# Latent attention of a two-block model on one core: six score banks in place of four, last queries normed inside the units

**Profile.** One profiled execution on the slowest core, in us unless ns is written; L12 is line 12 of the kernel. 1 busy time (PEld: TensorE's weight loads), 2 busy tenths in 40 slices (PEclk: granted clock), 3 DMA queues, 4 the chain that ended last, 5 costly groups with the idle time before them and its releaser, 6 DMA issues.

```text
span 2108.3 us, 38227 instructions
## 1 busy us (share of the span) xinstructions
PE 2043.8 (97%) x16508; PEld 1991.7 (94%) x16508; DVE 1432.3 (68%) x2157; ACT 1041.9 (49%) x1626; POOL 146.6 (7%) x230
## 2 busy tenths in 40 slices
PE   8999999999998999999999999889999999999999
PEld 7999999999997999999999998679999999999999
DVE  5787558886745698887787778647667555655554
ACT  5564445455544544564454446545445444554443
POOL 0005001110000011101101110200000000000000
PEclk9999999999999999999999999999999999999999
DMA  6441158884532588868878885225775555443553
GB/s 248 160 146 55 64 197 311 304 293 167 206 110 83 196 314 306 307 221 310 311 261 290 308 301 176 105 101 196 255 261 178 180 183 185 158 150 145 183 186 132
DMA packets 74387, 434.39 MB, mean 206 GB/s; under 512 B 8419, under 2 KB 8435, under 8 KB 34156
## 3 DMA queue, kind: packets, MB, share of 16 engines
q1 hardware_dynamic: 46460, 329.69, 42.9%
q0 software_dynamic: 27472, 100.69, 14.4%
q10 hardware_dynamic: 288, 1.57, 0.2%
HBM read 430.86 MB, written 1.06 MB: 205 GB/s over the span
## 4 chain that ended last, share of the span: by engine, by line
PE 87%; DVE 8%; ACT 2%; DMA 1%; issue 1%; SPq 0%; ACTq 0%; DVEq 0%
PE WRK L522 58%; PE ACC L522 28%; DVE low L1903 3%; DMA raw<-in_weights 1%; DVE AR L1925 1%; DVE PROJ L2066 1%; ACT high L1270 1%; DVE XL L1920 0%; DVE MRING L1973 0%; ACT AR L1772 0%; DVE X L1959 0%; ACT PROJ L1270 0%; DVE SIDE L2171 0%; ACT AR L1672 0%; DVE tiny L2351 0%
## 5 line engine op out<-in xcount | busy, mean ns | idle before, releaser
L522 PE MATMUL WRK<-XH,high 128*128 128x256 f32 x3312 | 952.3, 288 | 28.6 <-DVE XL L1920 27.9
L522 PE MATMUL WRK<-XL,high 128*128 128x256 f32 x3312 | 942.6, 285 | 0.0
L522 PE MATMUL WRK<-XH,low 128*128 128x256 f32 x3312 | 942.5, 285 | 0.0
L1903 DVE TENSOR_TENSOR low<-raw,high 128x1024 fp32r<-128x1024 f32 x618 | 729.1, 1222 | 284.8 <-ACT high L1270 284.2
L1270 ACT ACTIVATE high<-raw 128x1024 fp32r<-128x1024 f32 x618 | 617.7, 1048 | 258.4 <-DMA raw<-in_weights 170.8
L522 PEld LDWEIGHTS WRK<-XH,high 128*128 128x128 f32 x3312 | 641.5, 194 | 38.1 <-issue 27.0
L522 PEld LDWEIGHTS WRK<-XL,high 128*128 128x128 f32 x3312 | 641.8, 194 | 1.6 <-issue 1.2
L522 PEld LDWEIGHTS WRK<-XH,low 128*128 128x128 f32 x3312 | 641.2, 194 | 0.0
L522 PE MATMUL ACC<-HIDH,high 128*128 128x256 f32 x1232 | 351.0, 285 | 1.1 <-DVE HIDL L1987 1.1
L522 PE MATMUL ACC<-HIDH,low 128*128 128x256 f32 x1232 | 348.6, 283 | 0.0
L522 PE MATMUL ACC<-HIDL,high 128*128 128x256 f32 x1232 | 348.6, 283 | 0.0
(11 more groups left out here) (308 smaller groups left out, 1719.6 us busy)
## 6 DMA issues: line engine op xcount, KB each, us to landing
raw<-in_weights SPq DMA_DIRECT2D x309, 1024.0 KB, 5.0
MRING<-in_wmod POOLq DMA_DIRECT2D x184, 512.0 KB, 5.1
cst<-in_cst SPq DMA_DIRECT2D x1, 1536.0 KB, 16.2
PROJ<-bias_line POOLq DMA_DIRECT2D x1, 1536.0 KB, 8.2
SIDE<-in_mem SPq DMA_DIRECT2D x4, 256.0 KB, 4.0
X<-in_x SPq DMA_DIRECT2D x1, 1024.0 KB, 11.4
SIDE<-in_mem POOLq DMA_DIRECT2D x1, 1024.0 KB, 5.3
SIDE<-in_ctx ACTq DMA_DIRECT2D x1, 1024.0 KB, 8.5
```

Of the source, the lines that this page charges most:

```text
L522: return te.matmul(out, lhsT, rhs, start=start, stop=stop, **kw)
L1903: last = ve.tensor_tensor(m.low[:, n % RAW, cols], m.raw[:, n % RAW, cols], m.high[:, n % HIGH, cols].bitcast(F32), ALU.subtract)
```

**Timings so far.**

| what | before |
|---|---|
| time, median of 3 runs | 2113.8 us (2110.26 to 2117.03) |
| the profiled execution's own time | 2109.58 us |
| its span in the profile | 2108.3 us |
| TensorE matmul busy | 2043.8 us (97%) |
| VectorE busy | 1432.3 us (68%) |
| ScalarE busy | 1041.9 us (49%) |
| GpSimd busy | 146.6 us (7%) |
| granted TensorE clock, mean | 0.986 |
| chain that ended last, by engine | PE 87%, DVE 8%, ACT 2%, DMA 1%, issue 1% |

**Computes.**

```python
def project_a(h, w_in, qk_g):
    z = h @ w_in                       # 1024 x 1280: 512 q, 128 k, 128 v, 512 pool
    q = rms_norm_2(z[..., :ATTN_WIDTH].reshape(b, n, N_Q_HEADS, HEAD_DIM_2), qk_g[0])
    k = rms_norm_2(z[..., ATTN_WIDTH:ATTN_WIDTH + KV_WIDTH].reshape(b, n, N_KV_HEADS, HEAD_DIM_2), qk_g[1])
...
def gqa_attend(q, k, v):
    qg = q.reshape(b, nq, N_KV_HEADS, Q_GROUP, HEAD_DIM_2)
    sc = jnp.einsum('bqhgd,bkhd->bhgqk', qg, k, preferred_element_type=jnp.float32) * ATTN_SCALE
    pr = jax.nn.softmax(sc, axis=-1).astype(v.dtype)
    return jnp.einsum('bhgqk,bkhd->bqhgd', pr, v).reshape(b, nq, ATTN_WIDTH)
...
def multiscale_pool(p, pool_w, pool_scale):
    for gi, w in enumerate(POOL_WINDOWS):     # 2, 4, 8, 16
        mean = (csg[:, hi] - csg[:, lo]) / (hi - lo).astype(jnp.float32)[None, :, None]
        outs.append((mean - pf[..., sl]).astype(p.dtype) @ pool_w[gi])
    return jnp.concatenate(outs, axis=-1) * pool_scale
...
            q, k, v, p = project_a(h, w_in_a[e], qk_norm_g[e])
            q = apply_axial_rope(q, rope_tabs)
            k = apply_axial_rope(k, rope_tabs)
            attn = latent_attention(q, k, v, kc, vc)
            x = x + m[:, :, 5] * combine_a(attn, p, pool_w[e], pool_scale[e], w_out_a[e])
```

**Modification.** The scores and turned tiles go round six banks, four of `WRK` and two of `ACC`, and the wait of the scores for copied banks is dropped. The columns of `in_a` are ordered anew: queries 1 stand last, as slot 5 (two blocks); values and the pool's blocks come one slot sooner, and slot 4 is the one with a single block. The norm and rotation sums of queries 1 (`query_norm(1)`) leave the projection and stand behind the scores of pair 1; VectorE's `queries(1)` follows its second pair, and ScalarE's root follows unit 1. The pool's windows begin once slot 4 is copied. Its products come in two halves behind pairs 3 and 4 (one bank, `ACC` 3), and their scaling on VectorE behind units 6 and 8.

```diff
@@ -470,8 +470,10 @@
         self.turn = m.MIX[:, 8:12, :].rearrange("p b t -> p (b t)")
 
         self.key_sums = [m.ACC[:, g, :] for g in range(2)]
-        self.query_sums = [m.WRK[:, 3, :], m.ACC[:, 0, :]]
-        self.key_turned, self.query_turned = m.ACC[:, 2, :], [m.ACC[:, 3, :], m.ACC[:, 1, :]]
+        self.query_sums = [m.WRK[:, 3, :], m.ACC[:, 2, :]]
+        self.key_turned, self.query_turned = m.ACC[:, 2, :], [m.ACC[:, 3, :], m.ACC[:, 3, :]]
+
+        self.ring = [m.WRK[:, i, :] for i in range(4)] + [m.ACC[:, i, :] for i in range(2)]
 
         self.units = [(g, 2 * pair + h, a) for g in range(2) for pair in range(2) for a in range(TT2) for h in range(2)]
 
@@ -1124,7 +1126,8 @@
             def run():
                 te.wait_ge(s.head_squared, n + 2)
                 if n:
-                    te.wait_ge(s.head_rooted, 2)
+                    te.wait_ge(s.vt_out, 3)
+                    te.wait_ge(s.rope_done, 2)
                 mm(w.query_sums[n], m.c("half"), w.two(w.query_squares, n)).then_inc(s.head_summed, 1)
                 for b in range(2):
                     last = mm(w.query_turned[n][:, b * S:(b + 1) * S], w.rope[0], m.PROJ[:, 2 * n + b, :])
@@ -1132,7 +1135,7 @@
             return run
 
         def turn_values():
-            te.wait_ge(s.copied, a + 4)
+            te.wait_ge(s.copied, a + 3)
             te.wait_ge(s.rope_done, 1)
             for kt in range(4):
                 last = te.transpose(w.key_turned[:, kt * P:(kt + 1) * P], w.VT[:, kt * P:(kt + 1) * P], ident)
@@ -1141,8 +1144,8 @@
         def bank_free(u):
             return None if u == 0 else (s.copied, ac + u) if u < 3 else (s.copied, a + u - 2)
 
-        project(SLOTS["in_a"], bank_free, "attn", ring=2, together=False, blocks=lambda u: (0, 1) if u < 5 else (0,),
-                beside={1: key_norm, 2: query_norm(0), 3: query_norm(1), 4: turn_values})
+        project(SLOTS["in_a"], bank_free, "attn", ring=2, together=False, blocks=lambda u: (0,) if u == 4 else (0, 1),
+                beside={1: key_norm, 2: query_norm(0), 4: turn_values})
 
         base, units = UNITS["latent"][0], len(w.units)
 
@@ -1151,12 +1154,12 @@
             part, block = w.part(g, h)
             if n in (0, 8):
                 te.wait_ge(s.rope_done, 2 + n // 8)
-            mm(m.WRK[:, n % 4, :], m.PROJ[part, block, half * P:(half + 1) * P], w.KK[part, g, :]).then_inc(s.scored, 1)
+            mm(w.ring[n % 6], m.PROJ[part, block, half * P:(half + 1) * P], w.KK[part, g, :]).then_inc(s.scored, 1)
 
         def turn(n):
             te.wait_ge(s.shared, base + n + 1)
             for kt in range(4):
-                last = te.transpose(m.WRK[:, n % 4, kt * P:(kt + 1) * P], w.prob(m, n)[:, kt * P:(kt + 1) * P], ident)
+                last = te.transpose(w.ring[n % 6][:, kt * P:(kt + 1) * P], w.prob(m, n)[:, kt * P:(kt + 1) * P], ident)
             last.then_inc(s.turned, 1)
 
         def values(j):
@@ -1171,33 +1174,36 @@
             if j in (3, 7):
                 last.then_inc(s.valued_out, 1)
 
-        def pool_weights():
+        def pool_weights(half):
             te.wait_ge(s.pooled, 1)
-            for g in range(4):
-                last = mm(m.ACC[:, g // 2, (g % 2) * S:(g % 2 + 1) * S], m.s("pool_w")[:, g * P:(g + 1) * P],
-                          w.pooled[:, g, :])
+            if half:
+                te.wait_ge(s.heads_out, 2)
+            for i in range(2):
+                g = 2 * half + i
+                last = mm(m.ACC[:, 3, i * S:(i + 1) * S], m.s("pool_w")[:, g * P:(g + 1) * P], w.pooled[:, g, :])
             last.then_inc(s.pool_out, 1)
 
         te.wait_ge(s.copied, a + 6)
-        te.wait_ge(s.head_rooted, 4)
+        te.wait_ge(s.head_rooted, 3)
         pairs = units // 2
         for j in range(pairs + 1):
             if j < pairs:
-                if j >= 2:
-                    te.wait_ge(s.turned_copied, base + 2 * j - 2)
                 scores(2 * j)
                 scores(2 * j + 1)
+            if j == 1:
+                query_norm(1)()
             if j:
                 turn(2 * j - 2)
                 turn(2 * j - 1)
             if j == 2:
-                te.wait_ge(s.vt_out, 3)
+                te.wait_ge(s.head_rooted, 4)
             if j >= 2:
                 values(j - 2)
+            if j in (3, 4):
+                te.wait_ge(s.rope_done, 3)
+                pool_weights(j - 3)
             if j == 5:
-                te.wait_ge(s.rope_done, 3)
-                pool_weights()
-        te.wait_ge(s.heads_out, 2)
+                te.wait_ge(s.heads_out, 3)
         te.wait_ge(s.latent_out, 1)
         open_sums(range(3))
         add_out("out_a", 0, 8, range(6))
@@ -1722,7 +1728,7 @@
             ac.activation(heads(w.key_squares, 2), w.KK, ACT.Square).then_inc(s.head_squared, 1)
 
         def query_squares(n):
-            ac.wait_ge(s.copied, COPIED["in_a"][0] + n + 2)
+            ac.wait_ge(s.copied, COPIED["in_a"][0] + (2, 6)[n])
             ac.activation(heads(w.two(w.query_squares, n), 2), w.queries(m, n), ACT.Square).then_inc(s.head_squared, 1)
 
         def root(sums, out):
@@ -1740,12 +1746,8 @@
                 for g in range(2):
                     root(w.key_sums[g], w.two(w.key_root, g))
             if u == 3:
-                query_squares(1)
                 ac.wait_ge(s.head_summed, 2)
                 root(w.query_sums[0], w.two(w.query_root, 0))
-            if u == 4:
-                ac.wait_ge(s.head_summed, 3)
-                root(w.query_sums[1], w.two(w.query_root, 1))
             if u == 5:
                 ac.wait_ge(s.vt, 3)
                 copy(w.vtok.rearrange("p k d -> p (k d)"), w.key_turned).then_inc(s.vt_out, 1)
@@ -1753,39 +1755,43 @@
             sums = bank(2 + u)
             if u == 0:
                 last = copy(w.KK[:, :, S:2 * S], sums)
-            elif u < 3:
-                last = copy(w.queries(m, u - 1), sums)
-            elif u == 3:
+            elif u == 2:
                 copy(w.VT[:, S:2 * S], sums[:, 0, :])
                 last = copy(w.pool[:, 0, :], sums[:, 1, :])
+            elif u == 3:
+                last = copy(w.pool[:, 1:3, :], sums)
             elif u == 4:
-                last = copy(w.pool[:, 1:3, :], sums)
+                last = copy(w.pool[:, 3, :], sums[:, 0, :])
             else:
-                last = copy(w.pool[:, 3, :], sums[:, 0, :])
+                last = copy(w.queries(m, u // 4), sums)
             last.then_inc(s.copied, 1)
+        query_squares(1)
 
         base, units = UNITS["latent"][0], len(w.units)
 
         def weigh(n):
             least, total = w.stats(m, n)
             ac.wait_ge(s.maxed, base + n + 1)
-            ac.activation(w.prob(m, n), m.WRK[:, n % 4, :], ACT.Exp, bias=least, scale=-1.0, accum_out=total
+            ac.activation(w.prob(m, n), w.ring[n % 6], ACT.Exp, bias=least, scale=-1.0, accum_out=total
                           ).then_inc(s.weighted, 1)
 
         def turned(n):
             ac.wait_ge(s.turned, base + n + 1)
-            copy(w.turned(m, n), m.WRK[:, n % 4, :].rearrange("p (k q) -> p k q", k=4)).then_inc(s.turned_copied, 1)
+            copy(w.turned(m, n), w.ring[n % 6].rearrange("p (k q) -> p k q", k=4)).then_inc(s.turned_copied, 1)
 
         for n in range(units + 2):
             if n < units:
                 weigh(n)
             if n >= 2:
                 turned(n - 2)
-            if n == 12:
+            if n == 1:
+                ac.wait_ge(s.head_summed, 3)
+                root(w.query_sums[1], w.two(w.query_root, 1))
+            if n == 13:
                 ac.wait_ge(s.valued_out, 3)
                 copy(m.MIX[:, 0:2, :], heads(m.ACC[:, 2, :], 2)).then_inc(s.latent_out, 1)
             if n == 14:
-                ac.wait_ge(s.heads_out, 2)
+                ac.wait_ge(s.heads_out, 3)
                 mix_high(0, 8, w.mixed(m, 0))
                 mix_high(1, 8, w.mixed(m, 1))
         ac.wait_ge(s.latent_out, 1)
@@ -2444,14 +2450,14 @@
                 gains()
             if u == 3:
                 keys()
-            if u in (4, 5):
-                queries(u - 4)
+            if u == 4:
+                queries(0)
 
         base, units = UNITS["latent"][0], len(w.units)
 
         def least(n):
             ve.wait_ge(s.scored, base + n + 1)
-            ve.tensor_reduce(w.stats(m, n)[0], m.WRK[:, n % 4, :], AX_X, ALU.min).then_inc(s.maxed, 1)
+            ve.tensor_reduce(w.stats(m, n)[0], w.ring[n % 6], AX_X, ALU.min).then_inc(s.maxed, 1)
 
         def share(n):
             _, total = w.stats(m, n)
@@ -2465,11 +2471,15 @@
             least(n + 1)
             share(n)
             share(n + 1)
-            if n == 10:
-                ve.wait_ge(s.pool_out, 1)
-                for g in range(4):
-                    last = ve.tensor_scalar(m.MIX[:, 4 + g, :], m.ACC[:, g // 2, (g % 2) * S:(g % 2 + 1) * S],
-                                            m.v("pool_scale", g, 1), None, ALU.mult)
```

(14 more changed lines are left out.)

**After the run.** The edit hardly moved the run time (-0.26%).

| | before | after |
|---|---|---|
| median of 20 runs | 2114.45 us (2106.09 to 2119.66) | 2108.7 us (2105.36 to 2114.0) |
| ratio to before | | 0.9974, 95% interval 0.9965 to 0.9983 |
| the profiled execution's own time | 2109.58 us | 2110.25 us |

A forecast was written before the change was run, and what follows sets the result against it. The units were taken as bound by a round trip between engines, then by VectorE's own 3.4 us a pair, with TensorE the bound outside. 7.5 + 1.5 - 0.5 = 8.5 us, from 2113.8 to 2105.3 us, range 2099 to 2111.5.

The forecast's parts named there:

- The case held likelier: Whole kernel: faster by over 0.3%, chance 0.67, against 0.29 for within 0.3% and 0.04 for slower.
- the bank term: Units: six banks have the next pair's scores ready before VectorE asks; 1 us for each of seven to eight pairs, 7.5 us.
- The norm taken out of the projection: Norm of queries 1 moves from projection to units, where TensorE idles: 1.5 us less, and the units start sooner.
- Moves counted as nothing: VectorE's rotation of queries 1, pool products and scalings only move within the units and are not removed: counted as nothing.
- the dip that was forecast: Units, rotation behind pair 1: TensorE idles some 3 us, then at half clock needs about 6 us a pair.
- The 0.5 us taken off: Units: allowance for TensorE's lower clock after idling, only 0.5 us because the kernel before had such a stretch too.
- The rival built on the clock: Units: low clock through five pairs instead of two, TensorE at 6 us a pair; near 2114 or 2116 us; no own chance.
- TensorE outside the units: Outside the units TensorE is busy without a gap, so a microsecond taken from projection or units should reach the end.

**Why the prediction was right in its direction and too high in its size.**

The forecast was 8.5 us less, by a sum of 7.5 us for the banks, 1.5 us for the norm of the last queries taken out of the projection, and 0.5 us off for the clock. Measured was a ratio of 0.9974, about 5.5 us, inside the range given (2099 to 2111.5 us; 2108.7 us measured), and 4.93 us by the traces from the projection to the last share. The case held likelier, faster by over 0.3%, was not the one met: 0.26% is within 0.3%.

**The cause of the measured gain: the banks.** With four banks put back in the changed kernel the last share came 3.84 us later, and the time was 2114.09 us, a ratio of 0.9994 to before (0.9985 to 1.0003), so the timed gain was gone. VectorE's row extremes waited 5.7 us for scores in the kernel before, 3.9 us in the changed kernel with four banks, and 0.2 us with six. A plain pair fell from 4.36 to 3.29 us (forecast: 3.4 us). The mechanism was the one forecast: the scores waited for ScalarE to copy an earlier turned tile, and behind that wait lay VectorE's own order of extremes and shares.

**The step that failed: the bank term, forecast as 7.5 us for seven to eight pairs, measured as 3.84 us.** It took about 1 us, the idle time of a plain pair (0.98 us), for nearly all pairs. The wait totals of the kernel before put it near 5.7 us at most, in five pairs; the first two pairs never wait, and where the pool scalings stand VectorE is busy meanwhile. In the changed order with four banks only three pairs had a wait left to remove, 1.48, 1.04 and 0.98 us, since the rotation of queries 1 stands ahead of pair 2 and one half of the pool scalings of 0.88 us ahead of pairs 4 and 5. These three waits are 3.50 of the 3.84 us. The plan filled the gaps of the round trip and removed the round trip as well; the same gap can be gained only once.

**The norm taken out of the projection: forecast as 1.5 us, which came for the first scores and wasn't shown for the end.** The scores begin 1.50 us sooner after the change (23.94 against 25.44 us behind a common split). But VectorE's first extreme waited for them in neither kernel: it stood straight behind the rotation of queries 1 before and straight behind a weight split after, and came 2.06 us sooner. What all the moves together bring, with four banks kept, is 1.09 us at the last share.

**Moves counted as nothing: nearly right, and one cost overlooked.** The forecast took VectorE to run at its own pace once scores are ready. It didn't look at what runs on GpSimd beside it. With the pool windows left out, the changed kernel's last share came 3.28 us sooner (ratio to before 0.996), the old kernel's only 1.86 us sooner (ratio 0.999). The reason can be read from the instructions: beside the windows VectorE's work grew by about 2.3 us before (a rotation step 1.34 in place of 0.69 us, shares 1.50, 0.88 and 0.71 in place of 0.49 us), and by about 5.5 us after (the last weight split of the projection alone 5.49 in place of 2.35 us, a rotation step 1.34 in place of 0.69 us, shares 1.93, 0.69 and 0.60 in place of 0.49 us), of which 1.89 us would have been spent waiting for scores. Started one slot later the windows cost the same: the split fell from 5.49 to 2.35 us, shares and rotation grew, and the last share moved by 0.07 us. Without windows in either kernel the change brings 6.35 us at the last share, with them 4.93 us, so 1.42 us went to GpSimd.

**The clock: the dip that was forecast came, but the mean rose.** The 0.5 us taken off stood for a lower clock behind the rotation of queries 1. There TensorE waited 2.18 and 0.50 us, its granted clock was 0.57 from 1362.94 to 1366.94, 16 products took 1.98 us in place of 1.09 us, and VectorE then waited 0.95 us for the first pool half. But over the units the granted clock rose from 0.84 to 0.96. Before, it was 0.50 (1.2 GHz) from 1354 to 1362, behind a wait of TensorE of 3.82 us; after the change no wait of the first two pairs is longer than 1.83 us, and the clock stayed at 1.00 (2.4 GHz) from 1346 to 1362. Which of the two kernels pays more for its dips, and so whether the 0.5 us had the right sign, no run separates. The rival built on the clock, a low clock through five pairs, didn't come.

Of the 3.84 us of the banks the clock carries little. With four banks it was 0.50 ahead of pair 2 too, and the extremes of pair 2 began at the same distance as with six (37.44 and 37.43 us). At pair 3 it was 0.57, and the wait of 1.48 us there is 0.50 us longer than the 0.98 us of a plain pair; so 0.5 us is an estimate, from these rows, of the most that is the clock's.

**TensorE outside the units.** The forecast called it busy there without a gap. In the kernel before it was busy for 14.78 and 16.80 of two stretches of 20 us behind the units (1400 to 1440). The conclusion drawn from it, that a microsecond taken from the stage reaches the end, agrees with the runs all the same: 4.93 us in the stage, about 5.5 us in the time.

**What one profile can't show.** The spans of the two profiled executions are 2108.3 and 2108.9 us although the stage is 4.93 us shorter: 3.37 us of it went right behind the units, where the granted clock in two stretches of 20 us was 0.92 and 0.99 in the execution of before and 0.83 in that of after. The gain had to be read by the distance between two instructions of the stage, or from many runs.

**What to carry to other kernels.**

What a wait per round is worth is bounded by the sum of the waits that the trace shows, not by the wait of one round times the rounds: take the total of the wait view as about the most (here three waits of 3.50 us gave 3.84 us), and strike out the rounds in which other moved work already fills it. When a change makes an engine the one that sets the pace, look at what slows that engine's instructions, here GpSimd beside VectorE. And moving such a collision doesn't remove it if it meets the same engine in the next stretch.

**What the runs showed of the hardware.**

In these traces VectorE's instructions that read from SBUF alone took up to two to four times as long while GpSimd's copy and arithmetic ran, and GpSimd's own grew too; those that read PSUM kept their time. GpSimd after the change:

```profile
1340.90 1.01 POOL L2629 MEMSET PROJ<- 128x1088 f32 x1
1341.97 1.49 POOL L2631 COPY AR<-PROJ 128x1024 f32<-128x1024 f32 x1
...
1345.94 2.40 POOL L2635 TENSOR_TENSOR AR<-PROJ 128x810 f32<-128x810 f32 x1
1348.41 1.95 POOL L2637 TENSOR_TENSOR PROJ<-AR 128x536 f32<-128x536 f32 x1
```

The split (`low<-raw,high`, 128x1024 twice) took 5.49 us beside these and 2.35 us without them; a share (`AR<-AR`, 128x512) took 1.93 us and 0.49 us. The extremes, which read PSUM, took 1.28 us in both kernels (1.27 us beside a GpSimd addition where the windows start one slot later), and the rotation steps beside GpSimd's memset (1340.49 to 1341.83) stayed at 0.75 and 0.68 us. GpSimd's addition at 1345.94 took 2.40 us beside the split and 1.60 us when it ran one slot later. The Trainium skill, page "SBUF — State Buffer", section "Who interferes with whom", says that a VectorE instruction with two SBUF inputs contends with a GpSimd instruction that reads SBUF and not with one that only writes; this trace agrees, with 5.49 against 2.35 us, and 0.75 us beside the memset. The share has one wide input only, and it grew as well, from 0.49 to 1.93 us. The same section says that VectorE's `tensor_reduce` never contends on this chip; the 1.28 us here don't speak against it, but the extremes read PSUM, so no run here tests one that reads SBUF.
